# Expert gather from x itself, 22 weight slots, and the second tile's router logits in the merge

### What does this kernel compute?

```python
def expert_choice_moe(h, p):     # h: normed, scaled and shifted x, 256 x 1024
    affinity = softmax(h @ p['router_w'])                  # 256 x 16
    gates, idx = top_k(affinity.T, 32)                     # each expert's tokens
    xe = h[idx]                                            # 16 x 32 x 1024
    ye = (silu(xe @ w1) * (xe @ w3)) @ w2                  # 1024 -> 2048 -> 1024
    return scatter_add(idx, gates * ye)
x = x + m * rmsnorm(expert_choice_moe(h, p), norm2_post)
```

### What was edited?

The ring gets 22 slots and `ex_late` goes away. Slots 16 and 17 are laid over the merge's `gates`, and their pair is loaded once the second tile is mixed. The second tile's logits are computed in the merge too, on four column groups, whose partial sums are added by a small matmul with a constant matrix. The router phase ends with `mt`, the slot of each token at each expert: the normed copy of x, its high and low parts, the selection of all experts and the gather of all experts are removed. Instead each expert's 32 rows are gathered in the expert phase from x by a one-hot matrix that holds the norm's factor (8 matmuls of 256 columns), copied, turned by two transposes, and scaled and shifted. For expert e+1 this is issued between the matmuls of expert e's third product; for expert 0 it comes ahead of its first product. VectorE's loop over the experts is unrolled.

```diff
 TPE = 3 * KC
-ER = 20
-EX_LATE = 18
-ROUTER_XT = 185280
-ROUTER_W = 178688
-EX_LATE_BASE = 229344 - 2 * 4 * WT
+ER = 22
+ROUTER_XT = 229344 - 4 * KC * T
...
+        sb("up_to_slot", [P, (g.ex_base + 4 * WT * (FROM_GATES + 2 - R) - nc.sbuf_base) // 4])
...
+            sp.wait_ge(S["mixed"], TT)
+            load_expert_pair(nc, g, sp, I, FROM_GATES)
             freed = {s: max(i for i in range(out0, out0 + R) if i % R in (s, s + 1)) for s in (0, 2)}
             sp.wait_ge(S["mt"], 4)
...
-            pe.wait_ge(S["x"], 1)
-            turn_router(nc, g, 0).then_inc(S["rt_turned"], 1)
-            pe.wait_ge(S["rt_xt"], 2)
-            pe.wait_ge(S["router_bent"], 2)
-            for k in range(KC):
-                mm_(ps[:, 5, 0:NE], g.ones[:, 0:P], bent[:, k], start=k == 0, stop=k == KC - 1)
-            for k in range(KC):
-                mm_(ps[:, 4, 0:NE], xt[:, k, 0:P], g.router_w[:, k], start=k == 0, stop=k == KC - 1)
+            for t in range(TT):
+                pe.wait_ge(S["x"], t + 1)
+                turn_router(nc, g, t).then_inc(S["rt_turned"], 1)
+                if t == 0:
+                    pe.wait_ge(S["router_bent"], 4)
+                    mm_(ps[:, 5, 0:NE], g.ones[:, 0:P], shifted[:], start=True, stop=True)
+                pe.wait_ge(S["rt_xt"], 2 * t + 2)
+                for j in range(2):
+                    for c in range(4):
+                        mm = mm_(ps[32 * c:32 * c + 32, 4, P * t:P * t + P], g.router_w[:, 4 * j + c], xt[:, 4 * j + c, P * t:P * t + P],
+                                 start=j == 0, stop=j == 1)
+                mm.then_inc(S["rt_sums"], 1)
+                pe.wait_ge(S["rt_partial"], t + 1)
+                mm_(ps[:, 5, NE * t + NE:NE * t + 2 * NE], partial[:, t], by_group[:], start=True, stop=True)
...
+            act.wait_ge(S["rt_sums"], 1)
+            nc.scalar.copy(partial[:, 0], ps[:, 4, 0:P]).then_inc(S["rt_partial"], 1)
+            act.wait_ge(S["x"], 2)
+            nc.scalar.activation(tmp[:, 1], g.x[:, 1], ACT.Square, accum_out=g.ss[:, 1:2]).then_inc(S["rt_squares"], 1)
+            act.wait_ge(S["rt_mean"], 1)
+            nc.scalar.activation(g.ss[:, 4:6], g.ss[:, 2:4], ACT.Sqrt).then_inc(S["rt_root"], 1)
+            act.wait_ge(S["rt_turned"], 2)
+            nc.scalar.copy(*router_half(g, 1, 1)).then_inc(S["rt_xt"], 1)
+            nc.scalar.activation(ss[:, 6:7], g.ones[:, 0:1], ACT.Exp)
...
+            dve.wait_ge(S["rt_squares"], TT)
+            v.tensor_scalar(g.ss[:, 2:4], g.ss[:, 0:2], 1.0 / D, EPS, ALU.mult, ALU.add).then_inc(S["rt_mean"], 1)
+            dve.wait_ge(S["rt_turned"], 2)
+            v.tensor_copy(*router_half(g, 1, 0)).then_inc(S["rt_xt"], 1)
+            dve.wait_ge(S["rt_root"], 1)
+            ch(v.reciprocal(g.ss[:, 6:8], g.ss[:, 4:6]))
+            dve.wait_ge(S["rt_sums"], 2)
+            v.tensor_copy(partial[:, 1], ps[:, 4, P:2 * P]).then_inc(S["rt_partial"], 1)
...
-            sp.dma_start(iota[:], I["k_iota"]).then_inc(S["consts"], 16)
-
-            assert nc.sbuf_base <= EX_LATE_BASE + 4 * WT
-            load_first_late(nc, g, sp, I, 1)
-            for n in range(R, EX_LATE, 2):
-                if n > R + 6:
+            sp.dma_start(g.iota[:], I["k_iota"]).then_inc(g.iota_in, 16)
+            for n in range(R + 8, ER, 2):
+                if n != FROM_GATES:
                     load_expert_pair(nc, g, sp, I, n)
 
...
-            turn_router(nc, g, 1).then_inc(S["turned"], 1)
-            pe.wait_ge(S["xt"], 2)
-            for k in range(KC):
-                mm = nc.tensor.matmul(ps[:, 4, NE:2 * NE], xt[:, k, P:2 * P], g.router_w[:, k], start=k == 0, stop=k == KC - 1)
-            mm.then_inc(S["logits"], 1)
...
-            pe.wait_ge(S["xn_lo"], TT)
-            for k in range(KC):
-                if k >= 4:
-                    pe.wait_ge(S["xet"], k - 3)
-                for t in range(TT):
-                    if k == 0:
-                        pe.wait_ge(S["pick"], t + 1)
-                    for n, x in enumerate((xn_hi, xn_lo)):
-                        mm = nc.tensor.matmul(ps[:, 4 + k % 4, :], paired(x[:, t])[:, k // 2, k % 2], pick[:, t].rearrange("p e s -> p (e s)"),
-                                              start=t == 0 and n == 0, stop=t == TT - 1 and n == 1)
...
-            for t in range(TT):
-                nc.scalar.activation(g.xn[:, t], g.x[:, t], ACT.Copy, scale=g.ss[:, 6 + t:7 + t]).then_inc(S["normed"], 1)
-                act.wait_ge(S["normed"], t + 1)
-                nc.scalar.copy(xn_hi[:, t], g.xn[:, t]).then_inc(S["xn_hi"], 1)
-
-        @block.gpsimd
-        def _(pool):
-            nc.gpsimd.memset(zero, 0.0).then_inc(S["zeroed"], 1)
-            for t in range(TT):
-                pool.wait_ge(S["xn_hi"], t + 1)
-                nc.gpsimd.tensor_tensor(xn_lo[:, t], g.xn[:, t], xn_hi[:, t].bitcast(F32), ALU.subtract).then_inc(S["xn_lo"], 1)
 
...
-            for t in range(TT):
-                v.tensor_tensor(pick[:, t], mt[:, t].unsqueeze(2).to_broadcast([P, NE, CAP]),
-                                iota[:].unsqueeze(1).to_broadcast([P, NE, CAP]), ALU.is_equal).then_inc(S["pick"], 1)
-            for k in range(KC):
-                dve.wait_ge(S["gathered"], k + 1)
-                v.tensor_scalar(xet[:, k, :], ps[:, 4 + k % 4, :], g.scale[:, 2, k:k + 1], g.shift[:, 2, k:k + 1],
...
+            def gather(e):
+
+                pe.wait_ge(S["pick"], e + 1)
+                for t in range(TT):
+                    for q in range(4):
+                        mm = mm_(ps[32 * q:32 * q + 32, 6, 0:T], pick[:, t], g.x[:, t, T * q:T * q + T],
+                                 start=t == 0, stop=t == TT - 1)
+                mm.then_inc(S["gathered"], 1)
+
+            def turn_gathered(e):
+                pe.wait_ge(S["rows"], e + 1)
+                for h in range(2):
+                    mm = nc.tensor.transpose(ps[:, 6, T + P * h:T + P * h + P], rows[:].rearrange("s (p h) -> s h p", h=2)[:, h, :],
+                                             g.ident[:])
+                mm.then_inc(S["xturn"], 1)
...
-                            mm = mm_(ps[32 * q:32 * q + 32, 4 + u, :], xe[:, k], w[:, 512 * q:512 * q + 512],
+                            mm = mm_(ps[32 * q:32 * q + 32, 4 + u, :], xe[:, k % 2, k // 2], w[:, 512 * q:512 * q + 512],
...
+                    if e < NE - 1 and k == 1:
+                        gather(e + 1)
+                    if e < NE - 1 and k == 3:
+                        turn_gathered(e + 1)
...
+            def picked(e):
+
                 for t in range(TT):
-                    m = (mt[:, t, e:e + 1] if static else mt[:, t, bass.ds(e, 1)])
-                    a = (aff[:, t, e:e + 1] if static else aff[:, t, bass.ds(e, 1)])
-                    ins = v.scalar_tensor_tensor(wsel[:, t], iota[:].unsqueeze(1).to_broadcast([P, 4, CAP]), m,
-                                                 a.unsqueeze(1).to_broadcast([P, 4, CAP]), ALU.is_equal, ALU.mult)
+                    ins = v.tensor_scalar(pick[:, t], iota[:], mt[:, t, e:e + 1], g.ss[:, 6 + t:7 + t], ALU.is_equal, ALU.mult)
+                ins.then_inc(S["pick"], 1)
+
+            def take_rows(e):
+                dve.wait_ge(S["gathered"], e + 1)
+                v.tensor_copy(rows[:], ps[:, 6, 0:T]).then_inc(S["rows"], 1)
+
+            def take_turned(e):
+                dve.wait_ge(S["xturn"], e + 1)
+                src = ps[:, 6, T:2 * T].rearrange("p (h q s) -> p h q s", h=2, q=4)
+                ch(v.tensor_tensor(xe[:], src, by_features(g.scale), ALU.mult))
+                v.tensor_tensor(xe[:], xe[:], by_features(g.shift), ALU.add).then_inc(S["xe"], 1)
+
...
+            picked(0)
+            take_rows(0)
+            take_turned(0)
+            select(0)
+            for e in range(NE):
+                if e < NE - 1:
+                    picked(e + 1)
                 dve.wait_ge(S["silu"], e + 1)
                 dve.wait_ge(used, e * TPE + 2 * KC)
                 v.tensor_tensor(hid[:], ps[:, 5, :], silu[:], ALU.mult).then_inc(S["hid"], 1)
-
-            with dve.Fori(0, NE - 1) as e:
-                hidden(e)
-                dve.wait_ge(S["wturn"], e + 1)
-                prepare(e + 1, False)
```

More of the change, by code:

```diff
@@ L3436, in _ @@
             ch.sync()
-            dve.wait_ge(S["router_w"], 16)
-            for dst, by in ((g.router_w, g.scale), (bent, g.shift)):
-                v.tensor_tensor(dst[:], rw[:], by[:, 2, :].unsqueeze(2).to_broadcast([P, KC, NE]), ALU.mult).then_inc(S["router_bent"], 1)
+            dve.wait_ge(S["router_w"], 32)
+            v.memset(g.router_w[:, :, NE:2 * NE], 0.0).then_inc(S["router_bent"], 1)
+            for dst, by in ((g.router_w[:, :, 0:NE], g.scale), (bent[:], g.shift)):
+                v.tensor_tensor(dst, rw[:], by[:, 2, :].unsqueeze(2).to_broadcast([P, KC, NE]), ALU.mult).then_inc(S["router_bent"], 1)
+            dve.wait_ge(S["router_bent"], 3)
```

(71 more changed lines are left out.)

43 lines of the change are left out of this document (16 added, 27 removed).

### What does the profiler show before the change?

How to read it: one execution, slowest core, us unless ns; L and a number is a source line. 1 busy time by engine, 2 the same in 40 slices (tenths; PEclk the granted TensorE clock), 3 DMA queues, 4 the chain that set the end, 5 groups by cost and what they waited for, 6 DMA issues and landing times. The chain is left out here.

```text
span 2238.1 us, 36239 instructions
## 1 busy us (share of the span) xinstructions
PE 1728.9 (77%) x15830; PEld 1164.7 (52%) x15830; DVE 829.7 (37%) x1204; ACT 649.7 (29%) x1045; POOL 226.0 (10%) x222
## 2 busy tenths in 40 slices
PE   8999988979999978897889975655656566655554
PEld 8998986867878856886678741111111111111111
DVE  6654445766755666776556430000000000000001
ACT  5434445564324355434453310000000000000001
POOL 0100013430221122002420000000000000000000
PEclk9999998999999989898989988888787878788888
DMA  8554642236846522352216579999999999999997
GB/s 254 184 193 146 206 150 75 87 127 196 282 152 208 178 82 78 100 170 82 78 42 231 207 286 429 427 428 428 428 428 428 427 429 427 428 428 427 428 427 305
DMA packets 181905, 588.37 MB, mean 263 GB/s; under 512 B 11363, under 2 KB 144166, under 8 KB 156918
## 3 DMA queue, kind: packets, MB, share of 16 engines
q1 hardware_dynamic: 180550, 585.32, 67.8%
q10 hardware_dynamic: 1200, 0.76, 0.1%
HBM read 584.88 MB, written 1.17 MB: 262 GB/s over the span
## 5 line engine op out<-in xcount | busy, mean ns | idle before, releaser
L193 DVE TENSOR_TENSOR split_lo<-ring,split_hi 128x2048 fp32r<-128x2048 f32 (+1 forms) x126 | 293.5, 2332 | 191.8 <-ACT split_hi L186 191.0
L3743 PE MATMUL ps<-ex_ring,ex_xe 128*32 128x512 f32 x1440 | 223.2, 753 | 164.4 <-DMA ex_ring<-in_exp_w 164.4
L3824 DVE TENSOR_TENSOR ex_hid<-ps,ex_silu 128x512 f32<-128x512 f32 x16 | 11.1, 692 | 863.1 <-PE ps L3743 863.1
L222 PE MATMUL ps<-xt_hi,split_hi 128*128 128x256 f32 x984 | 283.6, 288 | 11.2 <-DVE xt_lo L351 5.2
L186 ACT CAST split_hi<-ring 128x2048 fp32r<-128x2048 f32 (+1 forms) x126 | 238.5, 1896 | 145.8 <-PE ps L224 125.3
L223 PE MATMUL ps<-xt_lo,split_hi 128*128 128x256 f32 x984 | 278.5, 283 | 0.0
L224 PE MATMUL ps<-xt_hi,split_lo 128*128 128x256 f32 x984 | 278.2, 283 | 0.0
L3743 PEld LDWEIGHTS ps<-ex_ring,ex_xe 128*32 128x32 f32 x1440 | 44.1, 124 | 337.6 <-DMA ex_ring<-in_exp_w 248.9
L222 PEld LDWEIGHTS ps<-xt_hi,split_hi 128*128 128x128 f32 x984 | 187.5, 191 | 23.2 <-issue 14.5
L222 PE MATMUL ps<-split_hi,xt_hi 128*128 128x256 f32 (+1 forms) x560 | 175.7, 314 | 16.7 <-DVE split_lo L193 7.0
L223 PEld LDWEIGHTS ps<-xt_lo,split_hi 128*128 128x128 f32 x984 | 187.7, 191 | 1.2 <-issue 1.2
(11 more groups left out here) (776 smaller groups left out, 2778.5 us busy)
## 6 DMA issues: line engine op xcount, KB each, us to landing
ex_ring<-in_exp_w SPq DMA_DIRECT2D x133, 2048.0 KB, 46.1
ring<-in_exp_w SPq DMA_DIRECT2D x39, 2048.0 KB, 45.7
ring<-in_w_in SPq DMA_DIRECT2D x55, 1024.0 KB, 5.3
ex_late<-in_exp_w SPq DMA_DIRECT2D x18, 2048.0 KB, 46.9
ring<-in_ffn_w_gate SPq DMA_DIRECT2D x22, 1024.0 KB, 6.1
ring<-in_ffn_w_up SPq DMA_DIRECT2D x22, 1024.0 KB, 5.5
ring<-in_ffn_w_down SPq DMA_DIRECT2D x22, 1024.0 KB, 4.9
ring<-in_mod_w SPq DMA_DIRECT2D x16, 1024.0 KB, 6.2
```

The costliest lines, as they stand in the source:

```text
L193: eng.tensor_tensor(g.wlo[:, s % H, 0:n], g.ring[:, i % R, 0:n], g.whi[:, s % H, 0:n].bitcast(F32), ALU.subtract).then_inc(g.tiles_split, 1)
L222: nc.tensor.matmul(out, lhs[0], rhs[0], start=start, stop=False, skip_group_check=shared)
L3743: mm = mm_(ps[32 * q:32 * q + 32, 4 + u, :], xe[:, k], w[:, 512 * q:512 * q + 512], start=k == 0, stop=k == KC - 1)
L3824: v.tensor_tensor(hid[:], ps[:, 5, :], silu[:], ALU.mult).then_inc(S["hid"], 1)
```

### What were the times without the change?

| | before |
|---|---|
| time, median of 3 (lowest to highest) | 2240.58 us (2240.55 to 2244.16) |
| time of the profiled execution: span | 2238.1 us |
| chain that ended last | DMA `ring<-in_exp_w` 37%, PE 3%, the other engines about 0% of the span |
| DMA busy, last 16 of 40 slices of the span | 9 tenths or more in the first 15 of them, 427 to 429 GB/s; 7 tenths in the last |
| PE busy in the same slices | 4 to 6 tenths |
| x complete for tile 2 (end of L3516) | 1284.49 us |
| first tile's logits on PE (L3366 and L3368) | 1282.72 to 1288.62 us |
| first instructions of the router phase | 1288.99 us (SP), 1289.04 us (DVE) |
| the same 16x256 operation, L1143 and L1146 | 2.10 us and 0.34 us |
| SP issues an expert pair in the merge | at 1237.56 us, then at the latest three at 1263.99, about 1271 and 1280.16 us |
| second tile mixed (end of the second L3491) | 1258.02 us |
| last `xet` part written, first `ex_xe` written | 1320.34 us, 1321.03 us |

### What happened to the run time?

Run time went down by 0.69%.

| | before | after |
|---|---|---|
| time, median | 2241.07 us, 4 runs | 2224.71 us, 4 runs (2223.96 to 2228.34) |
| ratio after to before, 95% interval | | 0.9931 (0.9917 to 0.9945) |
| span of the profiled execution | 2238.1 us | 2223.0 us |

The kernel became 0.7% faster, by 16.4 us in the medians. The prediction was 2221.6 us in a range of 2217 to 2229 us.

A forecast was written before the change was run, and what follows sets the result against it. The prediction took the kernel as bound by expert-weight transfer at 429 GB/s, so DMA idle time counts: 13.6 + 4.9 = 18.5 us, plus about 0.5 for ramps; 2240.6 - 19 = 2221.6 us, range 2217 to 2229.

The forecast's parts named there:

- The pair in the gates' memory: Merge, DMA idle 1250 to 1260 us: a pair issued at 1258 us moves 2.1 MB there, saving 4.9 us.
- The way to mt: Router phase: mt, each token's slot at each expert, comes at 1300.5 instead of 1308.30 us.
- earlier logits: Router phase: logits read at about 1289.3 instead of 1295.48 us, 6.2 us earlier.
- GpSimd's work being gone: Router phase: without GpSimd's work a 2.10 us operation takes about 0.35 us, 1.7 us more gained.
- The reason given for the 6.2 us: Merge: ends as before near 1288.6 us, as the first tile's logits get cheap on column groups, making room for the second's.
- about 4 us: From mt to expert 0: 12 us of selection, gather and xet become about 4 us; first product near 1305, not 1321 us.
- the gap closes: Around the first expert: eight tiles, 19.6 us, issued from 1289 us keep DMA busy until 1309 us, closing the idle gap.
- the idle stretch with its ramps: 1300 to 1330 us, ring full before TensorE begins the experts: 13.6 us of DMA idle saved, plus about 0.5 for ramps.
- The other side: Expert loop: gather, copy, turn and scaling hold back slots, 2.5 us an expert, 37.5 us in all, ending at 2259 us; slower 0.03.

### Why was the prediction right, and where its sizes were off?

**The main cause of the measured outcome.** The kernel's last 900 us are the transfer of expert weights at 428 GB/s, and the change cut the time for which that transfer stands still before it is steady. Counted as length x (1 - GB/s / 428) from the start of the merge phase, the merge's last 54 us lose 22.1 us in place of 27.0, and the 42 us around router and first expert 4.2 us in place of 16.5: 17.2 us together, and the span from the merge's start is 17.05 us shorter. Two parts taken back alone agree: with the pair of the gates' memory loaded in the router phase the first figure is 27.0 us again and the span 4.1 us longer; with 20 slots in place of 22 the second is 7.8 us and the span 3.4 us longer, though TensorE's first product came no later. These two rest on one trace each, as the intervals of their times overlap that of the changed kernel.

**The pair in the gates' memory, forecast 4.9 us.** Right: 4.9 us less lost in the merge. Undone alone it costs a little less, 4.1 us, since its bytes then help to fill the router phase.

**The way to mt (the slot of each token at each expert), forecast 6.2 us from earlier logits and 1.7 us from GpSimd's work being gone.** Right in sum: the logits came 6.0 us earlier, and 1.8 us came from one operation of the ranks on VectorE (L1143, a `tensor_scalar` of 16x256), which takes 0.34 us in place of 2.10 us with no GpSimd work beside it. With the logits of both tiles in the merge but the old gather kept it was still 2.11 us. The Trainium skill, "SBUF — State Buffer", section "Who interferes with whom", says that VectorE and GpSimd share a pair of ports as an exclusive lock, and lists `tensor_scalar` among the operations that can take it; by that rule VectorE's instruction waited until GpSimd's ended, and the trace agrees: in the kernel before GpSimd's subtraction ended at 1303.85 us and L1143 at 1304.00 us, and L1143 is long in both kernels with that subtraction and short in those without.

The reason given for the 6.2 us was only part of what earned them. It was that the first tile's logits get cheap on column groups and make room for the second's. With the second tile left in the router phase, and the first on column groups in the merge, the router phase began 3.4 us earlier than in the kernel before and the logits were read 5.3 us earlier, only 0.7 us later than in the changed kernel. So the second tile's place earned little. And 1.9 of the 5.3 us came from TensorE's clock: the second tile's transposes and logits, the same work, took 3.16 us at a granted clock of 1.00 (2.4 GHz) in place of 5.55 us at 0.50 (1.2 GHz). In the kernel before the clock had fallen at about 1284 us, before the first tile's logits were done; in every kernel with these on column groups it was still high there. The forecast had no term for this, so that its 6.2 us came out so near was in part luck. Why the clock stayed up longer is not shown. The parts overlap: the per-expert gather, with the first tile on column groups, moved the first reuse of a slot 12.6 us ahead, the logits of both tiles in the merge 7.0 us, both together 13.3 us.

**From mt to the first freed slot: "about 4 us" to the first product, and "the gap closes".** This is the part that was mis-sized. Of the 14.1 us that were put on the idle stretch with its ramps, 12.3 came. mt itself was on time (1300.5 us on the clock of the kernel before), but from there to the first product it took 5.5 us in place of the forecast 4 (12.8 us before), so this came 151.3 us after the merge's start, which is 1306.1 us on the clock of the kernel before, and not 1305. And the time from the first product to the issue of the first pair into a freed slot had no term in the forecast: it was 2.0 us before (1321.09 to 1323.07 us) and 3.7 us after (1308.02 to 1311.73 us). So the issue came at 1309.8 us on that same clock, just behind the 1309 us up to which the eight tiles of the router phase were to keep the DMA busy, and the gap did not close altogether.

Most of this is TensorE's clock. The one-time gather had kept TensorE at work up to the first expert, and the clock was at its higher level; with it gone TensorE did about 1 us of work in 1290 to 1300 us, the granted clock read 0.50 in 1300 to 1310 us, and the first expert's matmuls took 1061 ns in place of 592 ns. The Trainium skill, "TensorE: Matmul & The Clock Gate", section "Part 1: The HAM clock gate", has half rate as the state at rest and activity as what lifts it; the trace of the changed kernel agrees, with 0.50 behind that pause. With the clock held up by twelve added matmuls in the router phase, whose result is not used, the path from mt to the first reuse took 6.4 us (4.5 to the first product and 2.0 behind it) in place of 9.2 us, but they had held up mt itself by 4.3 us; with seven the clock fell again ahead of the first product, and the span differed by 0.4 us from the changed kernel's. So the low clock's 2.8 us on this path are shown in one run, and its share in the 1.8 us still lost around the first expert is only argued.

**The rest of the miss.** The forecast took 19.0 us off; the common clock shows 17.05 us, and the 1.8 us above are nearly all of the difference. The spans of the two profiled executions differ by 15.1 us only, as that after began its merge 1.95 us later, with nothing changed ahead of it; eight kernels with the same program up to there began it anywhere from 1151.65 to 1160.13 us. The medians differ by 16.4 us. Medians of four runs carry that spread too, so the causes are read from the common clock.

**The other side.** The strongest way to be slower was that gather, copy, turn and scaling within each expert hold slots back, for 37.5 us in all. The 800 us after the start-up ran at 428 GB/s with them, as before the change: they cost nothing that the rate shows.

### What carries over to other kernels?

When a kernel ends in a long transfer at full rate, count the time for which that transfer stood still before, stretch by stretch, and cost a change by how much of it is filled; here that sum explained the span of five of seven kernels within 0.2 us. The other two ended 1.5 us later than it says: their last 64x512 products, behind the end of the transfer, took 3.8 us in place of 2.0 us at the lower clock. So look behind the transfer too. Work moved into the stage that waits for the transfer was free here, and a pair of slots was worth 3.4 us of its 4.9 us of transfer, as long as the ring was full and its first consumer had not begun. Work taken off TensorE just ahead of a critical stretch can make that stretch slower (9.2 us here in place of 6.4 us), so price the first matmuls behind a new pause at the lower clock. And check at which clock the stage ran before: 1.9 us here came from work that no longer ran at the lower one.

### What I had not expected of the hardware

- The same program reached the merge at times from 1151.65 to 1160.13 us in eight profiled executions of eight kernels, 0.7% of that stretch, with no kernel changed there. That is half of the change's whole gain. The runs were made on at least three chips; how much of the spread is between chips is not shown.
- Not any added work keeps the clock up. Matmuls added in the router phase, while VectorE ranks the tokens, gave two outcomes: twelve that ended at 1301.47 us left it at the higher level for products from 1306.17 us on (592 ns each), while seven that ended at 1302.73 us did not for products from 1307.63 us on (6.24 us for 32 in place of 3.64 us). The pauses behind them were about equal, 4.7 and 4.9 us, with the same gather and transposes within. The clock had risen at about 1293.5 us in the run with twelve and at about 1299 us in that with seven, which were on different chips; what decided it is not shown.
- In the kernel before the granted clock was 0.51 and 0.50 in two stretches of 6 us (1283.80 to 1289.80 to 1295.80 us) in which TensorE was busy for 5.59 and 4.79 us, with matmuls of 16 columns and eight transposes. So the engine's busy time does not tell at which clock it ran.
- The clock at the kernel's very end was low in two of eight executions and high in six. It cost 1.5 us behind the last weights, as much as a tenth of the change.
